# The last four sample heads between the matmuls of the merge's first token segment, its loads in the last slots of the main loop

### Which function is being tuned?

```python
u = rms_norm(x, norm_pre)
z = jnp.einsum('btd,de->bte', u, w_in)
lru_x, lru_gate, gdn_qkv, gdn_gate, gdn_b, gdn_a, m_lru, m_gdn = jnp.split(z, offsets, axis=-1)
...
lru_out = h.astype(x.dtype) * jax.nn.silu(lru_gate)
...
def step(S, xs):          # the delta rule of one head, chunk by chunk; S is 128 x 128
    q_i, k_i, u_i, w_i, a_i, gl_i = xs
    v_new = u_i - jnp.einsum('bhck,bhkv->bhcv', w_i, S)
    o_i = jnp.einsum('bhck,bhkv->bhcv', q_i, S) + jnp.einsum('bhij,bhjv->bhiv', a_i, v_new)
    S = S * jnp.exp(gl_i)[..., None, None] + jnp.einsum('bhck,bhcv->bhkv', k_i, v_new)
    return S, o_i
...
p_lru = jnp.einsum('bte,ed->btd', lru_out, w_br_lru)
p_gdn = jnp.einsum('bte,ed->btd', gdn_out, w_br_gdn)
merged = jax.nn.sigmoid(m_lru) * p_lru + jax.nn.sigmoid(m_gdn) * p_gdn
y = jnp.einsum('btd,de->bte', merged, w_out)
x_new = x + rms_norm(y, norm_post)
```

### What was edited?

The separate tails of all engines are gone. In segment 0 of the merge, steps 1 to 4 each carry one sample head (4 to 7), its matmuls between the four products; the transposes of the small states move to steps 5 to 7. The first three products of step 0 are cut in halves and placed in slot 34 of the main loop. Their weights and the inputs of segment 0 are loaded from slot 33 on, the cast of the output weights is issued one slot sooner, and SBUF is laid out anew so that merge tensors lie over those that are free by then. Up to step 4 the merge products share four PSUM banks, from step 5 eight. The loads of the rest follow as the sample heads' states are stored.

```diff
+def tail_head(s, c):
+
+    return c + 3 if s == 0 and 1 <= c <= 4 else None
+
+
+def states_at(s, c, part):
+
+    if s or c < 5:
+        return ()
+    return (((), (0,), (1,)), ((2,), (3,), (4,)), ((5,), (6,), (7, 8)))[c - 5][part]
...
+            self.selc, self.eglS = sb(p, "selc", [128, 16]), sb(p, "eglS", [128, 16, 8])
         with ExitStack() as m:
+            self.mw = ring(m, "mwa", 2, [128, 4, KC, 128], BF16)
+            lx, gx = sb(m, "lx0", [128, KC, 512], BF16), sb(m, "gx0", [128, KC, 512], BF16)
+            self.ms = [ring(m, "ms%d_" % j, 2, [128, 512]) for j in range(2)]
+            self.mw += ring(m, "mwb", 2, [128, 4, KC, 128], BF16)
+            self.npb = sb(m, "npb", [128, D])
+            self.pad_to(m, "gap1", gw_mark)
             self.wout16 = sb(m, "wout16", [128, KC, D], BF16)
-            self.mgd = ring(m, "mgd", 2, [128, KC, 512], BF16)
-            self.npb = sb(m, "npb", [128, D])
-            self.mw = ring(m, "mw", 8, [128, 4, KC, 128], BF16)
-            self.gx, self.lx = ring(m, "gx", 2, [128, KC, 512], BF16), ring(m, "lx", 2, [128, KC, 512], BF16)
-            self.ms = [ring(m, "ms%d_" % j, 2, [128, 512]) for j in range(2)]
-            self.yt, self.xr = ring(m, "yt", 2, [128, D]), ring(m, "xr", 2, [128, D])
             self.ssD, self.junkd = sb(m, "ssD", [128, NT]), sb(m, "junkd", [128, D], BF16)
-            self.so48, self.so3, self.so17 = ring(m, "so48_", 2, [48, 512]), ring(m, "so3_", 2, [3, 512]), sb(m, "so17", [17, D])
+            self.pad_to(m, "gap2", slot_mark)
+            mgd0 = sb(m, "mgd0", [128, KC, 512], BF16)
+            self.mw += ring(m, "mwc", 4, [128, 4, KC, 128], BF16)
+            xr0 = sb(m, "xr0", [128, D])
+            self.pad_to(m, "gap3", s0_mark)
...
+    def pe_first(self, e, t, j, part):
+
+        if t != 34:
+            return
+        if (j, part) == (2, 0):
+            z = self.nz % 2
+            self.ring, self.ring_n, self.bank_of = [1 - z, 3, z, 7], 0, {}
+            self.ring_rel = {1 - z: [self.z_rel[1 - z]], 3: [(self.y_ok, (33, 2))], z: [(self.sil_ok[3], 32)],
+                             7: [(self.osq_ok, 32), (self.ot_ok, 32)]}
+        self.pe_gate(e, 0, 0, j, part)
+
+    def pe_gate(self, e, s, c, j, part):
+
+        c0, c1 = MSEGS[s]
...
+        if part == 0:
+            self.bank_of[(s, c, j)] = self.pe_free_bank(e, (self.ms_ok, (s, c, j - 2)) if j >= 2 else (self.mt_ok, (s, c, j)))
+            if s == 0:
+                e.wait_ge(self.d_mw[c % 4].s, self.d_mw[c % 4][c])
+            if j < 2:
...
+        for k in range(4 * part, 4 * part + 4):
+            x = src[:, k, 0:n] if j < 2 else self.xn[:, k, c0:c1]
+            ins = e.matmul(self.bank(self.bank_of[(s, c, j)])[:, 0:n], lhsT=self.mw[c][:, j, k, :], rhs=x, start=(k == 0), stop=(k == KC - 1))
+        if part == 1:
+            ins.then_inc(*self.mp_ok.up((s, c, j)))
...
+    def pe_tail_products(self, e, i):
+        if i is None:
+            return
...
+            e.wait_ge(self.wsq_ok.s, self.wsq_ok[i - 1])
+        e.wait_ge(self.d_s0[i % 2].s, self.d_s0[i % 2][(i, 3)])
+        for s_ in range(16):
+            ins = e.matmul(self.bank(5)[:, s_ * 16:(s_ + 1) * 16], lhsT=self.old(i, s_ // 4)[:, s_ % 4, :],
+                           rhs=self.wq32[:, i - 4, s_, :, :].rearrange("p a t -> p (a t)"), start=True, stop=True)
+        ins.then_inc(*self.s0z_ok.up(i))
...
+    def pe_tail_kv(self, e, i, v):
+        if i is None:
+            return
+        if (i, v) == (4, 0):
+            e.wait_ge(self.wT_ok.s, self.wT_ok[33])
+        elif (i, v) == (4, 1):
+            e.wait_ge(self.s32_ok.s, self.s32_ok[(32, 3)])
+        else:
+            e.wait_ge(self.snew_ok.s, self.snew_ok[(i, v - 2) if v >= 2 else (i - 1, v + 2)])
         e.wait_ge(self.kd_ok.s, self.kd_ok[33])
...
+        e.wait_ge(self.vnm_ok.s, self.vnm_ok[(i, v // 2)])
+        e.matmul(self.bank((2, 6)[v % 2]), lhsT=self.kdS[:, i - 4, :],
+                 rhs=self.half(v // 2)[:, 4 * (v % 2):4 * (v % 2) + 4, :].rearrange("p s t -> p (s t)"), start=True, stop=True).then_inc(
+            *self.kvS_ok.up((i, v)))
...
-            gl = self.d_gl[s % 2]
             for c in range(8):
-                srcs = (self.lx[s % 2], self.gx[s % 2])
-                for j in (2, 3, 0, 1):
-                    b = self.pe_free_bank(e, (self.ms_ok, (s, c, j - 2)) if j >= 2 else (self.mt_ok, (s, c, j)))
-                    self.bank_of[(s, c, j)] = b
-                    if s == 0:
-                        e.wait_ge(self.d_mw[c % 4].s, self.d_mw[c % 4][c])
-                    if j < 2:
-                        e.wait_ge(gl.s, gl[(s, 1)])
-                    for k in range(KC):
-                        x = self.xn[:, k, c0:c1] if j >= 2 else srcs[j][:, k, 0:n]
-                        ins = e.matmul(self.bank(b)[:, 0:n], lhsT=self.mw[c][:, j, k, :], rhs=x, start=(k == 0), stop=(k == KC - 1))
-                    ins.then_inc(*self.mp_ok.up((s, c, j)))
-                if s == 0:
-                    self.pe_state(e, c)
-                    if c == 7:
-                        self.pe_state(e, 8)
-                for i in outs_at(s, c):
-                    self.pe_out(e, i)
-        for i in outs_at(5, 0):
-            self.pe_out(e, i)
+                i, last = tail_head(s, c), tail_head(s, c - 1)
+                if (s, c) == (0, 5):
+                    self.ring, self.ring_n = self.ring + [5, 4, 6, 2], 0
+                    self.ring_rel.update({5: [(self.wsq_ok, 7)], 4: [(self.oS_ok, 7)], 6: [(self.snew_ok, (7, 3))], 2: [(self.sO_act, "ol1")]})
+                self.pe_branch(e, s, c, 2)
+                self.pe_tail_products(e, i)
+                self.pe_tail_kv(e, last, 2)
+                self.pe_tail_kv(e, last, 3)
+                self.pe_branch(e, s, c, 3)
+                self.pe_tail_u(e, i)
+                self.pe_states(e, s, c, 0)
+                self.pe_branch(e, s, c, 0)
+                self.pe_tail_o(e, i)
+                if (s, c) == (0, 5):
...
+                self.pe_branch(e, s, c, 1)
+                self.pe_tail_kv(e, i, 0)
+                self.pe_tail_kv(e, i, 1)
+                self.pe_states(e, s, c, 2)
+                for k in outs_at(s, c):
+                    self.pe_out(e, k)
...
-                    m = self.ms[j][i % 2][:, 0:n]
-                    e.scalar_tensor_tensor(out=m, in0=m, scalar=1.0, in1=self.bank(self.bank_of[(s, c, j)])[:, 0:n], op0=ALU.add,
-                                           op1=ALU.mult).then_inc(*self.mt_ok.up((s, c, j)))
-                if s == 0:
-                    self.dve_state(e, c)
-                    if c == 7:
-                        self.dve_state(e, 8)
-                for i in outs_at(s, c):
-                    self.dve_out(e, i)
-        for i in outs_at(5, 0):
-            self.dve_out(e, i)
+                i = tail_head(s, c)
+                self.dve_tail_new(e, tail_head(s, c - 1))
+                self.dve_tail_v(e, i)
+                self.dve_states(e, s, c, 0)
+                self.dve_gate(e, s, c, 0)
+                self.dve_tail_o(e, i)
+                if (s, c) == (0, 5):
+                    self.dve_otS(e, 33)
+                self.dve_states(e, s, c, 1)
+                self.dve_gate(e, s, c, 1)
+                self.dve_states(e, s, c, 2)
...
     def pool_cast(self, e, t):
 
-        if not 0 <= t < 33:
-            return
-        if t == 32:
-            e.dma_start(out=self.wo_d, in_=self.wout_d).then_inc(*self.d_cast.up(t))
+        if not 0 <= t < 32:
             return
         c, j = t // 4, t % 4
         src = (self.wbl_d[c], self.wbg_d[c], self.winr[48 + c], self.winr[56 + c])[j]
         e.dma_start(out=self.mw_d[c, :, j, :, :], in_=src).then_inc(*self.d_cast.up(t))
-
...
+    def sp_first(self, e, t):
+
+        if t != 33:
+            return
+        e.wait_ge(self.lo_ok.s, self.lo_ok[33])
+        e.wait_ge(self.lsc_ok.s, self.lsc_ok[33])
+        e.wait_ge(self.d_lo[0].s, self.d_lo[0][32])
+        e.wait_ge(self.d_lo[1].s, self.d_lo[1][33])
+        e.wait_ge(self.d_cast.s, self.d_cast[32])
+        self.sp_mw(e, 0)
+        e.wait_ge(self.d_go[0].s, self.d_go[0][29])
+        self.sp_gl(e, 0)
+        for c in range(1, 4):
+            self.sp_mw(e, c)
+        e.dma_start(out=self.npb[:], in_=self.npost_d.broadcast_to([128, D])).then_inc(*self.d_row.up(2))
...
+        e.wait_ge(self.d_go[0].s, self.d_go[0][31])
+        e.wait_ge(self.d_go[1].s, self.d_go[1][32])
         e.wait_ge(self.d_pgs.s, self.d_pgs[7])
+        for c in range(4, 8):
...
+        self.sp_tail(e, 4)
+        self.sp_tail(e, 5)
+        e.wait_ge(self.d_sn[0].s, self.d_sn[0][(4, 3)])
+        e.wait_ge(self.d_sn[1].s, self.d_sn[1][(5, 3)])
+        self.sp_gl(e, 1)
...
         e.wait_ge(self.d_sn[1].s, self.d_sn[1][(7, 3)])
-        e.wait_ge(self.lo_ok.s, self.lo_ok[33])
-        e.wait_ge(self.sO_pool.s, self.sO_pool["go1"])
-        e.wait_ge(self.snew_ok.s, self.snew_ok[(7, 3)])
```

(212 more changed lines are left out.)

163 lines of the change are left out of this document (53 added, 110 removed).

### Where does the old version spend its time?

How to read it: one execution, slowest core, us unless ns; L and a number is a source line. 1 busy time by engine, 2 the same in 40 slices (tenths; PEclk the granted TensorE clock), 3 DMA queues, 4 the chain that set the end, 5 groups by cost and what they waited for, 6 DMA issues and landing times.

```text
span 1329.7 us, 28629 instructions; the slowest of 8 cores (1318.5 to 1329.7 us)
## 1 busy us (share of the span) xinstructions
PE 1054.9 (79%) x7379; PEld 605.7 (46%) x7379; DVE 876.3 (66%) x1814; ACT 845.9 (64%) x1616; POOL 759.1 (57%) x945
## 2 busy tenths in 40 slices
PE   2556878788787777878878887776767999999994
PEld 2342445445444444535444454444543544445572
DVE  3664889999999978898898988985151332222221
ACT  3753788888888878778778877776201124445463
POOL 3233677868877787887788788664230122223332
PEclk9767999999999989999999999887568999999997
DMA  9601251542624443455264432535346641313222
GB/s 210 173 7 46 46 87 37 83 65 41 90 49 61 71 92 53 76 81 88 62 114 82 78 65 44 107 81 87 74 131 218 200 163 64 111 64 96 95 83 77
DMA packets 90187, 118.15 MB, mean 89 GB/s; under 512 B 8521, under 2 KB 62921, under 8 KB 88754
## 3 DMA queue, kind: packets, MB, share of 16 engines
q1 hardware_dynamic: 78002, 92.71, 27.5%
q0 software_dynamic: 12032, 23.63, 12.9%
HBM read 112.16 MB, written 38.27 MB: 113 GB/s over the span
## 4 chain that ended last, share of the span: by engine, by line
PE 46%; issue 16%; DVE 13%; ACT 11%; POOL 8%; DMA 4%; DVEq 1%; POOLq 1%; ACTq 0%; SPq 0%
PE ps L983 18%; PE ps L575 5%; PE ps L1003 4%; PE ps L582 4%; DVE s_cv L1613 4%; DVE s_rw L1714 2%; DMA s_xt<-xp 2%; PE ps L914 2%; PE ps L732 2%; PE ps L741 2%; ACT L1292 2%; ACT s_yT L1252 2%; DMA s_gx<-go_scratch 1%; ACT s_rs L1292 1%; ACT s_cv L1128 1%
## 5 line engine op out<-in xcount | busy, mean ns | idle before, releaser
L1613 DVE SCALAR_TENSOR_TENSOR s_cv<-ps,s_vecs,s_cv 128x509 f32<-128x509 f32 (+2 forms) x288 | 213.1, 740 | 19.9 <-ACT s_cv L1128 17.2
L575 PE MATMUL ps<-s_xn,s_gw 128*128 128x512 bf16 x512 | 143.6, 406 | 38.9 <-DVE s_zc L1619 22.4
L1714 DVE TENSOR_TENSOR s_rw<-ps,s_p2I 128x512 bf16<-128x512 f32 x196 | 134.1, 684 | 35.1 <-PE ps L732 34.4
L1252 ACT CAST s_yT<-ps 128x512 bf16<-128x512 f32 x192 | 111.8, 582 | 51.7 <-PE ps L741 51.1
L582 PE MATMUL ps<-s_xn,s_gw 128*128 128x512 bf16 x512 | 139.3, 397 | 1.8 <-ACT s_wT L1268 1.3
L983 PE MATMUL ps<-s_xn,s_mw 128*128 128x512 bf16 (+2 forms) x640 | 126.4, 351 | 12.7 <-DMA s_mw<-mw_scratch 12.7
L1901 DVE SCALAR_TENSOR_TENSOR s_ms<-s_ms,ps 128x512 f32<-128x512 f32 (+2 forms) x80 | 47.6, 607 | 133.1 <-PE ps L983 124.1
L2285 POOL TENSOR_TENSOR s_mgd<-s_ms 128x512 bf16<-128x512 f32 (+2 forms) x40 | 44.0, 1104 | 133.3 <-DVE s_ms L1901 133.3
L2296 POOL TENSOR_TENSOR s_yt<-s_yt,s_xr 128x1024 f32<-128x1024 f32 x17 | 40.0, 2355 | 113.2 <-DVE s_yt L1916 113.2
L732 PE MATMUL ps<-s_nA,s_yT 128*128 128x128 bf16 x768 | 75.7, 222 | 32.4 <-ACT s_yT L1252 29.5
L1442 ACT ACTIVATE s_ms<-ps 128x512 f32<-128x512 f32 (+2 forms) x80 | 40.2, 533 | 95.9 <-PE ps L983 95.7
(11 more groups left out here) (331 smaller groups left out, 2954.1 us busy)
## 6 DMA issues: line engine op xcount, KB each, us to landing
s_Gr<-row_scratch SPq DMA_DIRECT2D x34, 256.0 KB, 4.1
s_Er<-row_scratch SPq DMA_DIRECT2D x34, 256.0 KB, 6.5
s_xt<-xp SPq DMA_DIRECT2D x16, 512.0 KB, 10.0
s_gw<-winr POOLq DMA_DIRECT2D x32, 256.0 KB, 7.3
s_mw<-mw_scratch SPq DMA_DIRECT2D x8, 1024.0 KB, 6.6
s_xr<-xp SPq DMA_DIRECT2D x16, 512.0 KB, 4.3
yp<-s_yt SPq DMA_DIRECT2D x16, 512.0 KB, 2.9
s_s<-sgS SPq DMA_DIRECT2D x24, 256.0 KB, 7.4
```

Of the source, the lines that this page charges most:

```text
L575: e.matmul(self.bank(b), lhsT=self.gw[h % 2][j][:, k, :], rhs=self.xn[:, k, s * 512:s * 512 + 512], start=(k == 0), stop=False)
L1252: e.copy(out=self.pick(self.yT, self.yTS, q)[:], in_=self.bank(3).rearrange(G3, t=128)).then_inc(*self.y_ok.up((q, k)))
L1613: ins = e.scalar_tensor_tensor(out=out[:, sh:512], in0=z[:, 0:512 - sh], scalar=w, in1=out[:, sh:512], op0=ALU.mult, op1=ALU.add)
L1714: e.tensor_tensor(out=self.rw[0][:], in0=self.bank(3).rearrange(G3, t=128), in1=self.p2I[:].unsqueeze(1).broadcast_to([128, 4, 128]), op=A ...
```

### How long did it take before?

| what | before |
|---|---|
| median of three runs | 1331.49 us |
| profiled execution | 1331.56 us, span of the shown core 1329.7 us |
| spans of the eight cores | 1318.5 to 1329.7 us |
| TensorE busy | 1054.9 us, 79% |
| VectorE, ScalarE, GpSimd busy | 66%, 64%, 57% |
| mean DMA rate | 89 GB/s |
| stretch 1000 to 1050 us | TensorE busy 45.50 of 50, granted clock 0.90 |
| stretch 1050 to 1200 us | TensorE busy throughout, granted clock 1.00 |
| wo_scratch<-wout, 2048 KB, issue to landing | 16.9 us |
| s_wout<-wo_scratch, 2048 KB, issue to landing | 11.4 us |
| s_mw<-mw_scratch, 1024 KB each | 6.6 us |
| s_lx and s_gx, 1024 KB each | 9.9 and 13.1 us |

### What was predicted before the run?

TensorE was taken to set the time from the loop's end: 81 us of work for 123.4 saves 42, less 3 (slot 34), 2 (clock) and 3 (copies) leaves 34, so 1297 us, 8 times in 10 between 1286 and 1312.

### Did it help?

The kernel now needs 2.2% less time.

The changed kernel takes 1303.3 to 1303.95 us against 1331.59 us before, a ratio of 0.978 (95% interval 0.9761 to 0.9799), some 28 us less. The median over all four of its executions, 1326.96 us, holds two in which the cores of one die had a lower mean clock; such executions are left out of the ratio and of what follows. The forecast was 1297 us, a saving of 34.

The account below looks back on a forecast made before the run.

Parts of the forecast that it names:

- The stretch from the tail to segment 1: From the tail's first products at 948.34 us to segment 1 at 1071.72: tail, reload gap and segment 0, 123.4 us.
- The TensorE work in it: Between the tail's start and segment 1: merge steps 50.1, transposes 7.9, four heads 20.7, sums 1; estimated at 81 us.
- Three merge products in slot 34 of the main loop at no cost: Three of step 0's products go into slot 34, whose waits should hide them; step 0 keeps a quarter, 1.73 us.
- The clock, sized at 2 us for its rise: In the changed stretch, TensorE's clock may need some microseconds to rise: 2 us off the saving.
- The strongest way to slower: Clock stays low through the mixed stretch: 156 us for 123.4, about 1364 us; slower by over 0.2% given 0.04.
- The wait in slot 34: First weights wait for the 2 MB cast (16.9 us), so slot 34 may wait for weights and inputs: 3 us.
- The state copies: Nine state copies stand in three steps with two buffers, behind a 2 MB weight load: 3 us off the saving.

### Why was the prediction right, and 6 us too hopeful?

The main cause of the outcome: the four sample heads now stand between the merge's products, where TensorE does them mostly at its full clock and with hardly a wait, and the merge's first loads no longer follow the heads. In the kernel before, the heads stood one behind another; from 948 to 989 us TensorE was busy 36.47 of 41 us at a granted clock of 0.58, so the low clock cost more there than the waits did. The 32 products of a head took 7.00, 6.64, 6.64 and 3.57 us; between the merge's products they take 3.48 each. After that it had waited 12.73 and 2.46 us for weights and inputs. In the changed kernel TensorE is busy 81.31 us from 962 to 1044 us, at a granted clock of 0.92.

How much each half gives: with the early loads and the new layout kept, but the heads done one behind another again, the kernel took 1322.06 us (ratio 0.994); with the heads between the products it takes 1303.6 us (0.978). Up to 7 of these 18.5 us are that run's own, as its heads took 47.4 us where they took 40 before: 3 for the clock at the last head's products, 4 for waits on state updates with fewer PSUM banks. So the interleaving gives 12 to 18 us, and the early loads the other 9 to 16 of the 28, with the delay that the cast brings already taken off.

Point by point:

- The stretch from the tail to segment 1 holds the whole change. Right: from segment 1 to the end it is 258.0 us before and after.
- The TensorE work in it, forecast at 81 us from 948.34 at the full clock. Right but for a slip: the terms given (50.1 for the merge's steps, 7.9 for the transposes, 20.7 for the heads, 1 for the sums) add up to 79.7. From head 4's first products at 961.84 to segment 1 at 1044.34 it took 82.5 us. The terms give 76.2 there (79.7 less the two groups of eight ahead), 5.7 are the clock, next, and 0.7 is a wait for the last head's state updates; that makes 82.6.
- Three merge products in slot 34 of the main loop at no cost, hidden in its waits. Nearly right: with the cast issued after the loop head 4 started 4.7 us later than before the change, and 3.5 of them are the two groups of eight.
- The clock, sized at 2 us for its rise. The mechanism was right in kind, the size and the place wrong. There is no one rise: on the slowest core each head's 32 passes run at a granted clock of 1.00 (3.48 us), TensorE comes out of them at its lower level, 1.2 GHz (0.50 from 965.32 to 968.75), and the eight merge products behind take 3.32, 3.21, 3.10 and 3.00 us in place of 1.73, 5.7 us in all. With a head's 16 products replaced by four wider ones that took 0.84 us together, the groups behind took 1.73 to 1.76 us and the granted clock of the stretch was 1.00 in place of 0.92. The strongest way to slower, a stretch at the low clock throughout, did not come: it was 0.92. The Trainium skill, "TensorE: Matmul & The Clock Gate", Part 1, says that the gate has just two levels, half and full rate. The trace agrees: 0.50 beside the group of 3.32 us, 1.00 beside those of 1.73.
- The wait in slot 34, sized at 3 us, through weights that wait for the 2 MB cast of the output weights. This is the step that failed most. The delay was 10 us on the slowest core, and it came from another transfer: the cast, issued one slot sooner, went out 1.8 us ahead of the last unit's row load (256 KB, awaited by GpSimd), which took 28.5 us in place of 7.1 and held up slot 33's chain ahead of any merge product. Only on core 4 did the chain lead to the first weights, as forecast. Casting after the loop, with nothing else changed, gave 1293.1 to 1295.3 us, 9 us less. The cast put back in its old slot gave nothing (1303.31 us), since it then met the early input load (35.4 us to landing on the slowest core, 14.6 in the changed kernel). In both places the cost is that of the cast beside a load that the chain needs. The prediction read the cast's 16.9 us as the time until it lands, and not as a time in which others do not land.
- The state copies, sized at 3 us. Wrong in the harmless direction: no TensorE wait for them is in the changed kernel's chain; with the cast after the loop one of 1.08 us showed.

The sum, from the slowest cores' chains: 3.5 us of products, 10 of delay and 82.5 are 96.0 us for 123.4, a gain of 27.4; the forecast had 89 for 123.4, a gain of 34. Of the 7 us between them the delay is 7 more than allowed, the clock 3.7 more, the wait for state updates 0.7 more, the copies 3 less and the slip in the sum 1.3 less. That the forecast came this near is in part luck: the copies and the slip, 4.3 us too much, offset as much of the 11.4 us that were missing. The time lay inside the range of 1286 to 1312.

On the shared transfers the Trainium skill, "DMA: Bandwidth & Descriptors", section "Issuing engines are not separate DMA queues", says that DMAs started by different engines run on the same 16 DMA engines and interleave. The trace agrees: from 900 to 933 us the cast's queue took 65.6% of the 16 engines' time and the queue of the row load, with all else on it, 17.0%. That the row load is slower fourfold (28.5 against 7.1 us) is this trace's number. Why a transfer of 256 KB lands only 3.6 us after one of 2 MB that was issued 1.8 us ahead of it is open; no run tried it.

### What carries over to other kernels?

Where a phase of small dependent steps runs at the low clock, look at the clock as well as at the waits before long independent matmuls are put between its steps: here the four heads' waits were 4 to 5 us, and 32 products that had taken 6.64 us took 3.48. A large transfer that is moved has a price where it lands, to be read as the list of loads that the chain awaits while it is in flight (14 to 28 us here); it belongs where there are none, and "earlier" is no direction of safety. Before a phase is taken apart for a measurement, its buffers and the order of its steps have to be given back too: with fewer buffers and another order the four heads took 53.6 us, with one buffer more and the old order 47.4, where they had taken some 40.

### What was not expected of the hardware?

- A 256 KB load took 28.5 us beside a 2 MB casting transfer on another queue, and 7.1 us without it; over the eight cores it took 19.9 to 28.5 us in the changed kernel and 6.5 to 9.2 before. The cast itself took 26.7 us, against 16.9 with less beside it. The other way round, a 1 MB input load took 35.4 us beside the cast and other early loads, against 11.8 to 15.2 us over the eight cores with the cast issued after the loop.
- The granted clock was 1.00 while a head's 32 float32 passes ran back to back for 3.48 us, and 0.50 in the 3.4 us behind the first of them, though TensorE was busy in all of it; the cost shows in the wide matmuls behind the passes (1.3 to 1.6 us each time on core 0). It did not follow every such run: on core 3 the groups behind heads 4, 5 and 7 took 1.74, 1.73 and 1.73 us, and behind head 6 it was 3.41 with the head's own products at 3.97. When the fall comes was not settled.
- TensorE can be busy nearly throughout and stay at the lower level: in the kernel before it was busy 27.05 of the 28 us from 948 to 976, at a granted clock of 0.50.
